# The modulation vectors of a diffusion block: four of six sections moved from VectorE reductions to TensorE rows

**Trace summary.** One profiled execution on the slowest core, in us unless ns is written; L12 is line 12 of the kernel. 1 busy time (PEld: TensorE's weight loads), 2 busy tenths in 40 slices (PEclk: granted clock), 3 DMA queues, 4 the chain that ended last, 5 costly groups with the idle time before them and its releaser, 6 DMA issues.

```text
span 483.3 us, 6721 instructions; the slowest of 8 cores (473.9 to 483.3 us)
## 1 busy us (share of the span) xinstructions
PE 425.5 (88%) x1950; PEld 314.3 (65%) x1950; DVE 362.9 (75%) x612; ACT 251.9 (52%) x388; POOL 30.2 (6%) x20
## 2 busy tenths in 40 slices
PE   2679799698899999989799699997987799999992
PEld 0259678688874444673545588877765688888871
DVE  1055431989967898478689998899786799999984
ACT  1073703425522566663095722269565488778772
POOL 0000000000000000000044544100000000000000
PEclk9999999798799999999999889999899699999998
DMA  7987283387079699999829137948999789999951
GB/s 209 314 268 233 78 263 118 108 265 245 18 216 300 210 261 337 323 326 289 328 69 370 71 101 226 302 169 262 301 338 312 266 257 312 339 344 314 341 226 43
DMA packets 33301, 116.87 MB, mean 242 GB/s; under 512 B 3953, under 2 KB 4209, under 8 KB 33266
## 3 DMA queue, kind: packets, MB, share of 16 engines
q1 hardware_dynamic: 33266, 116.45, 74.1%
HBM read 115.91 MB, written 0.52 MB: 241 GB/s over the span
## 4 chain that ended last, share of the span: by engine, by line
PE 55%; DVE 19%; DMA 11%; issue 7%; ACT 5%; SPq 1%; DVEq 1%; ACTq 0%
PE bank L472 40%; DMA raw<-wts 9%; PE bank L494 6%; DVE junk L1298 3%; DMA early<-wts 3%; PE bank L626 2%; DVE t L1664 2%; DVE wlo L1275 2%; DVE xa_lo L1318 2%; ACT xa_hi L959 1%; ACT whi L924 1%; PE bank L722 1%; PE bank L512 1%; DVE acc L1338 1%; DVE T L1674 1%
## 5 line engine op out<-in xcount | busy, mean ns | idle before, releaser
L924 ACT CAST whi<-raw 128x1024 fp32r<-128x1024 f32 x108 | 112.0, 1052 | 49.2 <-PE bank L472 25.8
L1275 DVE TENSOR_TENSOR wlo<-raw,whi 128x1024 fp32r<-128x1024 f32 x102 | 123.8, 1243 | 17.0 <-ACT whi L924 15.4
L494 PE MATMUL bank<-raw,hown 128*128 128x512 f32 x128 | 56.1, 594 | 0.4 <-DMA raw<-wts 0.4
L1298 DVE SCALAR_TENSOR_TENSOR junk<-raw,cBx 128x1024 bf16<-128x1024 f32 x32 | 43.6, 1390 | 11.3 <-DMA raw<-wts 11.2
L472 PE MATMUL bank<-xa_hi,whi 128*128 128x396 f32 (+2 forms) x128 | 44.0, 344 | 5.1 <-DVE gT L1358 5.1
L494 PEld LDWEIGHTS bank<-raw,hown 128*128 128x128 f32 x128 | 24.0, 190 | 29.9 <-issue 29.9
L472 PE MATMUL bank<-xa_lo,whi 128*128 128x396 f32 (+2 forms) x128 | 42.7, 334 | 0.0
L472 PE MATMUL bank<-xa_hi,wlo 128*128 128x396 f32 (+2 forms) x128 | 42.6, 332 | 0.0
L472 PE MATMUL bank<-whi,h2T_hi 128*128 128x512 f32 x88 | 35.7, 405 | 2.5 <-DVE h2T_lo L1796 2.5
L472 PE MATMUL bank<-P_hi,whi 128*128 128x512 f32 x80 | 32.6, 408 | 4.2 <-DVE T L1693 4.2
L472 PE MATMUL bank<-wlo,h2T_hi 128*128 128x512 f32 x88 | 35.4, 402 | 0.0
(11 more groups left out here) (305 smaller groups left out, 804.8 us busy)
## 6 DMA issues: line engine op xcount, KB each, us to landing
raw<-wts SPq DMA_DIRECT2D x188, 512.0 KB, 7.2
raw<-xnat SPq DMA_DIRECT2D x10, 512.0 KB, 8.0
raw<-xtc SPq DMA_DIRECT2D x8, 396.0 KB, 15.2
early<-wts SPq DMA_DIRECT2D x6, 512.0 KB, 15.1
gain<-gains SPq DMA_DIRECT2D x3, 512.0 KB, 8.8
raw<-xtc SPq DMA_DIRECT2D x4, 264.0 KB, 2.7
raw<-xtc SPq DMA_DIRECT2D x2, 512.0 KB, 5.8
hown<-xot SPq DMA_DIRECT2D x1, 528.0 KB, 17.5
```

The lines of the kernel that those rows point to most:

```text
L494: i = mm(B[bank][:, :], act[:, k, :], raw_of(un)[:, kk * HALF:(kk + 1) * HALF], start=(k == 0), stop=(k == KT - 1))
L924: nc.scalar.copy(whi[n % NSPLIT][:, :], raw_of(un)[:, :]).then_inc(s["hi_made"], 1)
L1275: v.tensor_sub(lo[:, :], raw_of(un)[:, :], hi[:, :].bitcast(F32)).then_inc(made[PLACE[un][0]], 1)
L1298: v.scalar_tensor_tensor(products(), raw_of(un)[:, :], 1.0, cBx[:, :], ALU.mult, ALU.mult, accum_out=mod[:, n:n + 1]).then_inc(done, 1)
```

**Old kernel.**

| | us |
|---|---|
| median of the timed runs (lowest, highest) | 483.14 (482.56, 492.81) |
| the profiled execution's own time | 484.85 |
| its span on the slowest core | 483.3 |
| spans of the 8 cores | 473.9 to 483.3 |
| TensorE busy | 425.5 (88%) |
| VectorE busy | 362.9 (75%) |
| ScalarE busy | 251.9 (52%) |
| chain that ended last | TensorE 55%, VectorE 19%, DMA 11%, issue 7%, ScalarE 5% |
| DMA | 116.87 MB, mean 242 GB/s |

**Computes.**

```
mod_x = silu(c) @ w_ada + b_ada            # 1024 x 6144: sections sh1, sc1, g1, sh2, sc2, g2 of 1024 each
mod_c = silu(c_ctx) @ w_ada + b_ada        # only sh1 and sc1 of it are used
h   = rmsnorm(x, norm1_g) * (1 + sc1) + sh1
out = mixers(h)                            # gates, q, k, v, o, u, vb, ga, gb from h @ w_in; mLSTM; spatial gating
x   = x + g1 * out
x   = x + g2 * swiglu(rmsnorm(x, norm2_g) * (1 + sc2) + sh2)
return rmsnorm(x, final_g)
```

**Modification.** All six sections go through TensorE in row form. The stream has 8 units of each of g1, sh2, sc2 and g2 in place of the 32 `ada` units: g1 between the third and fourth tapes and after, sh2 and sc2 between the whole projections, g2 between and after the `o` units, and none in the last mixing stage. sh1's first four units come with the first tape. The four products of a unit are matmuls in the same bank 7 as before; the copy of the sums is ScalarE's now, and VectorE adds the bias. The broadcast of the condition (`cond_row`, `cBx`) goes. In the first mixing stage the score banks are three instead of four, and q's four heads share two banks. ScalarE splits the third tape before it makes the own tokens' root and the shift (`keys_high(2)` moves up), VectorE likewise (`keys_low(2)`).

```diff
     for i in range(4):
-        seq += [("xt0", i), ("wk", i)]
+        seq += [("xt0", i), ("wk", i), ("sh", i)]
     seq += [("xt1", i) for i in range(KT // KCH[1][3])]
-    seq += [("sh", i) for i in range(KT)]
+    seq += [("sh", i) for i in range(4, KT)]
     seq += [("xt2", i) for i in range(KT // KCH[2][3])]
-    seq += [("ada", n) for n in ADA_KEYS]
+    seq += [("g1", i) for i in range(2)]
     seq += [("xt3", i) for i in range(KT // KCH[3][3])]
-    seq += [("ada", n) for n in ADA_POOL]
-    seq += [("wq", i) for i in range(4)]
-    for pair in (("vb", "u"), ("gb", "ga")):
-        for half in range(2):
-            seq += [(kind, 4 * half + i) for kind in pair for i in range(4)]
-    seq += [("ada", n) for n in ADA_MID] + [("o", i) for i in range(8)] + [("ada", n) for n in ADA_SCORES]
+    seq += [("g1", i) for i in range(2, KT)]
+    seq += [("wq", i) for i in range(4)] + [("sh2", i) for i in range(4)]
+    seq += [("vb", i) for i in range(4)] + [("u", i) for i in range(4)] + [("sh2", i) for i in range(4, KT)]
+    seq += [("vb", i) for i in range(4, 8)] + [("u", i) for i in range(4, 8)]
+    for n, (kind, half) in enumerate((("gb", 0), ("ga", 0), ("gb", 1), ("ga", 1))):
+        seq += [(kind, 4 * half + i) for i in range(4)] + [("sc2", 2 * n + i) for i in range(2)]
+    seq += [("o", i) for i in range(4)] + [("g2", i) for i in range(4)]
+    seq += [("o", i) for i in range(4, 8)] + [("g2", i) for i in range(4, KT)]
     seq += [("xn", c) for c in PH_ORDER[:CC]] + [("pb", i) for i in range(8)]
-    seq += [("xn", c) for c in range(MIX_FIRST)]
-    for n, c in zip(ADA_LAST, range(MIX_FIRST, LC)):
-        seq += [("ada", n), ("xn", c)]
-    seq += [("ada", n) for n in ADA_LAST[LC - MIX_FIRST:]]
+    seq += [("xn", c) for c in range(LC)]
...
# TensorE
             def modulation(kind, k):
                 un = (kind, k)
+                nth = MODS.index(kind)
+                if k == 0 and nth:
+                    pe.wait_ge(*((s["a1_made"], 1), (s["b1_made"], 2), (s["m2_made"], 1), (s["m2_made"], 2),
+                                 (s["m2_made"], 3))[nth - 1])
                 pe.wait_ge(*arrived(un))
                 for q in range(4):
                     i = mm(B[7][32 * q:32 * q + 32, 0:256], cs32[:, k, :], raw_of(un)[:, q * 256:(q + 1) * 256],
                            start=(k == 0), stop=(k == KT - 1))
...
-            for n in range(2):
-                i = mm(B[5 + n][:, :], one_row[:, :], cond_row[:, n * HALF:(n + 1) * HALF], start=True, stop=True)
-                i.then_inc(s["first_pe"], 1)
...
+            for k in range(4):
+                modulation("sh2", k)
...
             project_whole("gb", 0, 2, h_whole)
+            pe.wait_ge(s["MB_read"], 2)
+            for k in range(2):
+                modulation("sc2", k)
...
             project("o", 1, 1, h_own)
+            for k in range(4, KT):
+                modulation("g2", k)
+            modulation_columns("g2")
+            pe.wait_ge(s["m2_made"], 4)
...
# ScalarE
+            def rows_of_sums(kind):
+                act.wait_ge(*taken((kind, KT - 1)))
+                if MODS.index(kind):
+                    act.wait_ge(s["cols_made"], MODS.index(kind))
+                nc.scalar.copy(modrow[:, :], B[7][:, 0:256]).then_inc(s["rows_out"], 1)
...
             keys_high(1, [2, 3])
-            root(1, B[7][:, 0:W], rbo[:, :], W)
+            keys_high(2)
+            root(1, B[6][:, 0:W], rbo[:, :], W)
+            rows_of_sums("sh")
+            root_of(1)
             act.wait_ge(s["b1_made"], 2)
             act.wait_ge(s["k_done"], KJOBS)
             nc.scalar.copy(xa_hi[0][:, :, NCTX:NCTX + 2], b1[:, :, :]).then_inc(s["b_hi"], 1)
-            keys_high(2)
-            root_of(1)
...
# VectorE
-            def ada(n):
-                un = ("ada", n)
-                dve.wait_ge(*arrived(un))
-                done, value = taken(un)
-                v.scalar_tensor_tensor(products(), raw_of(un)[:, :], 1.0, cBx[:, :], ALU.mult, ALU.mult,
-                                       accum_out=mod[:, n:n + 1]).then_inc(done, 1)
...
+            def section(kind, dst, at):
+                nth = MODS.index(kind)
+                dve.wait_ge(s["cols_made"], nth + 1)
+                cols = B[7][:, 256:272].rearrange("p (s q c) -> p s q c", s=2, c=2)[:, :, :, 0]
+                v.tensor_tensor(dst.rearrange("p (q s) -> p s q", s=2), cols,
+                                bada[:, at:at + KT].rearrange("p (q s) -> p s q", s=2), ALU.add).then_inc(s["m2_made"], 1)
```

More of the change, by code:

```diff
@@ L58 @@
 CTX_TILES = (0, 1, 4, 5, 6, 7, 2, 3)
-ADA_KEYS, ADA_POOL = tuple(range(G1, G1 + 3)), tuple(range(G1 + 3, G1 + 10))
 BY_ROWS = (0, 1, 4, 5, 2, 3, 6, 7)
-ADA_MID = tuple(range(G1 + 10, G1 + 16))
-ADA_SCORES = tuple(range(G1 + 16, G1 + 24))
-ADA_LAST = tuple(range(G1 + 24, ADA))
 MIX_FIRST = 3
+MODS = ("sc", "sh", "g1", "sh2", "sc2", "g2")
 def sq_steps(cc, ui):
@@ L135 @@
 WHOLE = ("wq", "vb", "u", "gb", "ga", "pb")
-SPLITS = [u for u in SEQ if u[0] not in ("ada", "sc", "sh") and u[0] not in WHOLE and not u[0].startswith("xt")]
+SPLITS = [u for u in SEQ if u[0] not in MODS and u[0] not in WHOLE and not u[0].startswith("xt")]
 SPLIT = {u: n for n, u in enumerate(SPLITS)}
@@ L298, in build_program @@
     sg = sb_at("sg", [P, D], sgs)
-    junk = [sb("junk%d" % b, [P, D], BF16) for b in range(2)]
+    junk = [sb("junk%d" % b, [P, P], BF16) for b in range(2)]
     junk_a = sb("junk_a", [P, HALF], BF16)
@@ L313, in build_program @@
     one_eps = sb("one_eps", [P, 2])
-    mod = sb("mod", [P, ADA])
     cst2 = sb("cst2", [P, KT, 2])
-    modrow = sb_at("modrow", [P, 256], c0 + 32832)
-    cs32 = sb_at("cs32", [P, KT, 32], c0 + 33856)
+    modrow = sb("modrow", [P, 256])
+    cs32 = sb("cs32", [P, KT, 32])
     a1 = sb("a1", [P, 2, KT])
@@ L446, in _ @@
                 sp.dma_start(raw_of(un)[:, 0:width(un)], src).then_inc(raw_in[slot], 16)
-                if un == ("ada", ADA_LAST[0]):
+                if un == ("xn", MIX_FIRST):
                     sp.wait_ge(s["used"], after(("o", 7)))
@@ L514, in modulation, with modulation_columns @@
                 i.then_inc(made[PLACE[un][0]], 1)
-            def modulation_columns(nth):
-                pe.wait_ge(s["first_dve"], 1 + nth)
+            def modulation_columns(kind):
+                nth = MODS.index(kind)
+                pe.wait_ge(s["rows_out"], nth + 1)
                 for e2 in range(2):
@@ L521, in modulation_columns @@
                            start=True, stop=True)
-                i.then_inc(s["first_pe"], 1)
+                i.then_inc(s["cols_made"], 1)
             pe.wait_ge(s["silu_ct"], 1)
@@ L526, in _ @@
                 modulation("sc", k)
-            modulation_columns(1)
-            pe.wait_ge(s["ones_set"], 2)
-            pe.wait_ge(s["cond_in"], 16)
-            for n in range(2):
-                i = mm(B[5 + n][:, :], one_row[:, :], cond_row[:, n * HALF:(n + 1) * HALF], start=True, stop=True)
-                i.then_inc(s["first_pe"], 1)
-            pe.wait_ge(s["first_dve"], 1)
+            modulation_columns("sc")
+            pe.wait_ge(s["wg_made"], 1)
             def key_job(cc, j, tiles):
@@ L587, in _ @@
                             key_job(cc, j, range(ui * kts, (ui + 1) * kts))
[L588 to L606, removed]
+                        modulation("sh", ui)
+                    continue
+                for j in range(KJOBS):
+                    key_job(cc, j, range(KT))
+                    if cc == 1 and j == 0:
+                        pe.wait_ge(s["own_sq"], 1)
+                        pe.wait_ge(s["rss_read"], 1)
+                        for k in range(KT):
+                            i = mm(B[6][:, 0:W], ones, sqo[:, k, :], start=(k == 0), stop=(k == KT - 1))
+                        i.then_inc(s["rss_done"], 1)
+                    if j == (2 if cc == 1 else 1):
+                        square_sums(cc)
+                    if cc == 1 and j < 2:
+                        for k in range(4 + 2 * j, 6 + 2 * j):
+                            modulation("sh", k)
+                    if cc == 1 and j == 2:
+                        modulation_columns("sh")
+                    if cc >= 2 and j:
+                        modulation("g1", 4 * (cc - 2) + j - 1)
             pe.wait_ge(s["gT_made"], 1)
@@ L613, in _ @@
             i.then_inc(s["gates_done"], 1)
+            modulation_columns("g1")
             pe.wait_ge(s["hown_made"], 1)
             pe.wait_ge(s["k_evac"], 18)
-            pe.wait_ge(s["rss_read"], 5)
             for ui in range(4):
@@ L625, in _ @@
                         at = kk * HALF + m * P
-                        i = mm(B[4 + m][:, 0:W], raw_of(un)[:, at:at + P], hown[:, k, :], start=(k == 0), stop=(k == KT - 1))
+                        i = mm(B[4 + m // 2][:, m % 2 * W:(m % 2 + 1) * W], raw_of(un)[:, at:at + P], hown[:, k, :],
+                               start=(k == 0 and m % 2 == 0), stop=(k == KT - 1), skip_group_check=True)
```

(84 more changed lines are left out.)

20 lines of the change are left out of this document (3 added, 17 removed).

**Outcome.** The edit cost 4.8% of the run time.

| | before | after |
|---|---|---|
| median of the timed runs, us | 483.08 | 508.23 |
| lowest, us | 482.56 | 504.72 |
| span of the profiled execution, slowest core, us | 483.3 | 503.2 |
| TensorE busy, us | 425.5 | 442.6 |
| VectorE busy, us | 362.9 | 319.5 |

The ratio is 1.048, 95% interval 1.041 to 1.056: slower by 23 us, though VectorE has 43 us less to do and the bytes are the same.

The account below looks back on a forecast made before the run. The prediction took VectorE to bind the key stage, the DMA queues the whole projections and scores, and TensorE mostly the last mixing: 483 - 13 - 2 + 12 - 2 - 4 = 474, stated as 475 us, range 465 to 487.

Parts of the forecast that it names:

- Ten more units of 512 KB at 316 GB/s are 16.6 us; the 0.80 stretch has room for 5, so I add 12 us.: Whole projections and scores, about 140 to 240 us: DMA queues bind, 24 section units between wq and pb against 14; +12 us.
- TensorE's 12 us fall mostly into waits: Whole projections and scores: TensorE's 12 us of section matmuls fall mostly into time in which it waits for the queues.
- Denominators: 2 us off: Whole projections and scores: the denominators no longer stand behind eight products on VectorE, 2 us off.
- Key stage and start: About 80 to 135 us: ten products leave VectorE, 13 us off; at the start 2 us off for the broadcast matmuls.
- VectorE binds: Key stage: VectorE is the limit, busy 24 of 25 us at 100 to 125, queues at 0.70, TensorE with gaps.
- Last mixing stage: Last mixing and after: eight units and 10 us of VectorE leave a stretch TensorE mostly fills; 4 us off.
- The rival that the prediction named: ScalarE's splits and tapes hold the key stage, 5 us back; middle pays 16.6 plus TensorE; near 494 us; slower given 0.10.

**Why the prediction was wrong.**

The forecast was 475 us, 465 to 487, with 13 us off in the key stage, 2 off at the start, 12 on in the stage of whole projections and scores, 2 off at the denominators and 4 off at the end. Measured were 508 us as the median, and a ratio of 1.048, by which the kernel takes 23 us more than before. Main cause: 16 section units, 8.4 MB, the sections sh2 and sc2, were put ahead of the spatial products, into a stretch where TensorE had been busy 69.8 of 71.0 us and the queues stood at 0.82. With them the transfers set the pace. The stretch grew from 70.9 to 92.5 us. With those 16 loads alone taken away, and their matmuls kept, it took 82.5 us and the ratio fell from 1.048 to 1.020: 13 of the 23 us.

- **The step that failed: "Ten more units of 512 KB at 316 GB/s are 16.6 us; the 0.80 stretch has room for 5, so I add 12 us."** It netted 24 section units between wq and pb against 14 before, as if whole projections and scores were one stage that the queues bind. They are two stretches. All 14 had lain behind the whole projections. The change puts 16 ahead of the spatial products and leaves 8 behind. The first stretch pays 21.6 us. The second gets nothing for its 6 units fewer: the queues there fall from 1.00 to 0.66, and it takes 6.9 us more. The two together cost 28.5 us where +12 and, for the denominators, -2 were forecast. Moving products in the kernel before, without a new matmul, shows the asymmetry: eight moved from the last stage to behind the spatial products cost 12.9 us; 16 placed ahead of the spatial products, with eight fewer behind, cost 27.0 us in front and gave back 3.5 us (VectorE's order has a part in the 27.0, and may have one in the 12.9).
- **Part of the size was in the profile before.** In 25 us windows the queues stood at 0.80 from 150 us and at 1.01 from 175 us, and 0.80 was taken for room. TensorE was busy 24.5 of the 25 us in the same windows: a stretch with two limits close together. Four whole units took TensorE 7.0 us and 6.4 us to load; with two section units beside them, 8.0 and 9.6 us.
- **"TensorE's 12 us fall mostly into waits" held, with the loads there.** With each sh2 and sc2 unit read by one matmul of 16 columns, and every load kept, the stretch stayed at 94.9 us on one core and 95.9 on another. With the loads gone, the same thinner matmuls took it from 82.5 to 75.7 us. That is why moving the loads alone does not bring the old time back: without them TensorE's order is still 11.6 us longer than before (82.5 against 70.9), of which the width of the matmuls is 6.8 us.
- **"Denominators: 2 us off" went the other way, +6.9 us for that stretch.** They no longer stand behind eight products, but VectorE now waits for g2's columns ahead of them, 11.66 us in the trace. With that order changed alone the stretch fell from 44.0 to 40.6 us on every core. The other 3.5 us are about what g2's matmuls add to TensorE's order there, two times 1.93 us; no run takes these away.
- **Key stage and start, -15 us forecast, -7.0 us measured.** The direction was right: the chain of waits no longer runs through VectorE's products there. But TensorE soon became the limit: on core 0 it is busy 44.0 of the 44.0 us from 76 to 120, and the whole chain of waits runs through it. It had only 10.5 us of gaps there before, and section matmuls took 4.6 us of the new time, so 13 us could not come off. "VectorE binds" also rested on one window, busy 24.0 of 25 us; in the one before it VectorE was busy 14.7.
- **Last mixing stage, -4 us forecast, +0.2 us measured.** Eight products and loads that leave this stage bring nothing: in the kernel before, moving them away left it at 242.3 and at 244.0 us, against 242.3. What sets its time was not traced further; TensorE was busy 213 of 240 us in it before and 219 of 243 after.
- The rival that the prediction named, the key stage giving back only 5 us and the middle paying 16.6 us and several us of TensorE on top, ending near 494 us, had the better sizes and was still 12 us short: 494 us is 11 more than before, and 23 were measured. Its ground for the key stage, ScalarE's splits and the tapes, is not what the trace after shows: there TensorE is the limit.

The time of one unit is near what the Trainium skill states in "DMA: Bandwidth & Descriptors", section "Specifications", of about 358 GB/s as a core's share of HBM: by it, an estimate, 1.46 us for 524 KB. The traces show 327 GB/s in a full stretch, 1.60 us, and the traces decide.

Open: how the 92.5 us would look with the 16 units placed behind the spatial products in the kernel after; this was not tried. Nor was a ring of more buffers, which might load units ahead in the 18 us before the whole projections, where the queues stood at 0.27 to 0.63. How much of the 27.0 us of the early products is VectorE's order is not settled either.

**What to carry to other kernels.**

Cut a stage where its limit changes before netting what moves in and out of it: a load that leaves a stretch bound by TensorE's order gives back little, and one that lands where TensorE and the queues are nearly even costs most of its transfer: here 21.6 us for 16 units of 1.60 us each, their matmuls included. For each group of buffers in a fixed order, compare the time to compute it with the time to load it, and put units with many bytes and little computing where computing is long. When an engine is relieved of work, look at which in-order engine must now wait for the new producer, and put that wait behind what the others need first.

**What was not expected of the hardware.**

- Four matmuls into the four column groups of a bank, 32 columns each, took as long as one: 1.93 us for four units with four matmuls each, 1.91 us with one each. This agrees with the Trainium skill, "TensorEngine Tiling (Array Packing)", section "Tiling Modes", by which different tiles can execute in parallel. So leaving out three of four matmuls does not test what the matmuls cost; narrowing each unit's work to one matmul of 16 columns did.
- A wait of 2 us can cost TensorE nearly as much again. Behind 2.40 us of waiting for a transfer, and again behind 2.11 us, four whole units took 8.80 us in place of 7.03 us; the granted clock was 0.72 in the 6 us slice behind the first and 0.93 over the stretch, against 1.00 before. Behind 0.86 us of waiting they took 7.11 us.
